# RG-LRU blocks: VectorE's forward scan placed ahead of the next block's convolution

**Trace summary.** The page is one execution under the profiler, slowest core; times in us unless marked ns, Lnnn a source line. Parts: engine busy times, 40 slices in busy tenths (PEclk is TensorE's granted clock), DMA queues, the critical chain, the costliest instruction groups (busy, mean ns, idle before and its releaser), DMA issues.

```text
span 2733.3 us, 39975 instructions
## 1 busy us (share of the span) xinstructions
PE 2617.6 (96%) x14730; PEld 2533.4 (93%) x14730; DVE 1640.1 (60%) x3056; ACT 666.5 (24%) x1016; POOL 698.2 (26%) x395
## 2 busy tenths in 40 slices
PE   7999999899999999999999889789999999999998
PEld 4999999899999999999998778689999999999997
DVE  5878778458567567567586777855433343442444
ACT  5323223232101001001044544423110110110113
POOL 0221211222222222222223322422222232222321
PEclk9999999999999999999999999899999999999999
DMA  6422222312222222222222101121111111111111
GB/s 235 149 69 78 71 73 64 124 47 70 69 71 72 63 79 69 63 83 69 62 75 102 38 23 35 61 74 32 47 39 47 38 38 46 38 44 40 38 46 69
DMA packets 259139, 181.18 MB, mean 66 GB/s; under 512 B 9205, under 2 KB 253685, under 8 KB 258166
## 3 DMA queue, kind: packets, MB, share of 16 engines
q1 hardware_dynamic: 257924, 169.99, 20.2%
q10 hardware_dynamic: 1138, 10.21, 1.0%
HBM read 165.48 MB, written 14.69 MB: 66 GB/s over the span
## 4 chain that ended last, share of the span: by engine, by line
PE 87%; DVE 8%; issue 3%; ACT 1%; DMA 0%; ACTq 0%; DVEq 0%; POOL 0%; SPq 0%; POOLq 0%
PE psum L587 82%; PE psum L861 2%; DVE mod_sum L1227 1%; DVE work_f L1623 1%; DVE h_lo L1253 1%; DVE sumsq L1196 1%; PE mod_psum L612 1%; DVE x L1274 1%; PE psum L667 1%; DVE h_hi L1597 1%; DVE mod_sum L1222 0%; DVE s_bwd L1473 0%; PE psum L742 0%; ACT rate_f L1106 0%; PE ssq_psum L634 0%
## 5 line engine op out<-in xcount | busy, mean ns | idle before, releaser
L587 PE MATMUL psum<-h_hi,w_hi 128*128 128x384 f32 (+1 forms) x2880 | 680.8, 345 | 33.6 <-DVE h_lo L1253 23.9
L530 POOL CAST w_hi<-w_raw 128x1024 fp32r<-128x1024 f32 x184 | 193.8, 1053 | 1892.8 <-PE psum L587 1046.4
L587 PE MATMUL psum<-h_hi,w_lo 128*128 128x384 f32 (+1 forms) x2880 | 671.0, 341 | 0.0
L587 PE MATMUL psum<-h_lo,w_hi 128*128 128x384 f32 (+1 forms) x2880 | 670.0, 341 | 0.0
L587 PEld LDWEIGHTS psum<-h_hi,w_hi 128*128 128x128 f32 x2880 | 522.0, 191 | 45.7 <-issue 23.3
L587 PEld LDWEIGHTS psum<-h_hi,w_lo 128*128 128x128 f32 x2880 | 526.9, 191 | 0.0
L587 PEld LDWEIGHTS psum<-h_lo,w_hi 128*128 128x128 f32 x2880 | 526.8, 191 | 0.0
L1274 DVE SCALAR_TENSOR_TENSOR x<-psum,mod,x 128x768 f32<-128x768 f32 (+2 forms) x432 | 238.7, 611 | 478.4 <-PE psum L587 478.4
L532 POOL TENSOR_TENSOR w_lo<-w_raw,w_hi 128x1024 fp32r<-128x1024 f32 x184 | 444.9, 2418 | 14.7
L977 ACT ACTIVATE relu<-relu,bias 128x384 f32<-128x384 f32 x128 | 72.0, 610 | 1216.4 <-DVE relu L1325 1216.4
L587 PE MATMUL psum<-hid_hi,w_hi 128*128 128x384 f32 x1536 | 351.8, 336 | 2.8 <-DVE x L1274 2.8
(11 more groups left out here) (223 smaller groups left out, 1885.3 us busy)
## 6 DMA issues: line engine op xcount, KB each, us to landing
w_raw<-in_mlp_w SPq DMA_DIRECT2D x128, 512.0 KB, 3.9
mod_raw<-in_mod_w SPq DMA_DIRECT2D x160, 256.0 KB, 2.9
w_raw<-in_ab_w_in SPq DMA_DIRECT2D x24, 512.0 KB, 4.7
x_spill<-x ACTq DMA_DIRECT2D x2, 4608.0 KB, 13.9
w_raw<-in_lru_w_in SPq DMA_DIRECT2D x16, 512.0 KB, 3.9
x<-x_spill SPq DMA_DIRECT2D x2, 2880.0 KB, 9.6
x_rows<-in_x_sample SPq DMA_DIRECT2D x8, 512.0 KB, 7.5
scale_raw<-in_mod_w SPq DMA_DIRECT2D x8, 512.0 KB, 14.3
```

Of the source, the lines that this page charges most:

```text
L530: pool.tensor_copy(w_hi[:, s, :], w_raw[:, s, :]).then_inc(hi_done, 1)
L587: mm = pe.matmul(psum[:, s, c, 0:end - c * CH], w, v[:, k, c * CH:end], start=(first and n == 0 and w is hi[k] and v is in_hi), stop=(last ...
```

**Starting point.**

| | us |
|---|---|
| time, median of 3 runs | 2740.77 |
| the three runs | 2742.86, 2740.77, 2737.38 |
| span of the profiled execution | 2733.3 |
| TensorE busy | 2617.6 (96%) |
| VectorE busy | 1640.1 (60%) |
| ScalarE busy | 666.5 (24%) |
| GpSimd busy | 698.2 (26%) |
| one RG-LRU block, as 1580.30 to 1621.00 of the span | 40.7, of which TensorE 35.72 busy, VectorE 30.20, ScalarE 19.84, GpSimd 12.11 |

**Computes.**

```python
gate_in, x_in = jnp.split(h @ lru_w_in[o], 2, axis=-1)
xc = centred_dwconv(x_in, lru_conv_w[o], lru_conv_b[o])       # 4 taps
# for each direction:
r  = sigmoid(block_diag_linear(xc, wa, ba))
ig = sigmoid(block_diag_linear(xc, wx, bx))
log_a = -LRU_C * r * softplus(-lam)
a = exp(log_a)
mult = sqrt(-expm1(2.0 * log_a))
h_dir = linear_scan(a, mult * (ig * xc), h0)                  # h[t] = a[t] * h[t-1] + bx[t]
# both together:
mix = (gelu(gate_in) * (h_f + flip(h_b))) @ lru_w_out[o]
```

**Change tried.** In each loop turn VectorE's sequence was: the three-step chains of both directions; convolution of the next block; forward product; output gate of the next block; forward scan; backward product; backward scan; the rest. It becomes: the three-step chains; forward product; forward scan; convolution and output gate of the next block; backward product; backward scan; the rest. The product is followed by its own wait in both directions.

```diff
@@ -1607,16 +1607,14 @@
                     after(steps.done())
                     dve.scalar_tensor_tensor(out=work[d][:], in0=work[d][:], scalar=2.0, in1=work[d][:],
                                              op0=ALU.subtract, op1=ALU.mult).then_inc(under_root, 1)
-                if not last_block:
-                    convolution(b, 1)
                 for d in range(2):
+                    if d == 1 and not last_block:
+                        convolution(b, 1)
+                        output_gate(b, 1)
                     dve.wait_ge(root_ready, at(b, 2, d + 1))
                     dve.wait_ge(gated_ready, at(b, 2, d + 1))
                     dve.tensor_tensor(gated[d][:], work[d][:], gated[d][:], ALU.mult).then_inc(dve_step, 1)
-                    multiplied = steps.done()
-                    if d == 0 and not last_block:
-                        output_gate(b, 1)
-                    after(multiplied)
+                    after(steps.done())
                     for start, end, _row in runs:
                         step = 1 if d == 0 else -1
                         first = col(par, b + (R_LF, R_LB)[d]) if start == 0 else 0.0
```

**Estimate beforehand.** A cycle of waits closing over VectorE was to bound each block: 33 us plus 8 to 9 us of GpSimd stalls, 41 to 42.5 us, about 1 us more in each of six or seven blocks. Forecast 2747 us, range 2724 to 2764.

**Effect.** The edit hardly moved the run time (+0.22%).

| | before | after |
|---|---|---|
| time, median of 11 runs | 2740.84 us | 2746.1 us |
| lowest to highest | 2737.38 to 2744.75 us | 2743.81 to 2754.55 us |
| span of the profiled execution | 2733.3 us | 2743.5 us |
| mean RG-LRU block, L1603 of turn 0 to L1603 of turn 6, divided by six | 40.59 us | 41.83 us |
| GpSimd busy | 698.2 us | 719.0 us |

The ratio is 1.0022 with a 95% interval of 1.0014 to 1.0030: the change makes the kernel about 5 us slower. The two profiled spans differ by 10.2 us, more than the medians. Of that, 3.4 us is there before the first RG-LRU block (the first L1603 starts at 1479.95 before and 1483.32 after), 7.4 us arises over the six blocks that follow (243.51 and 250.95 us), 0.8 us in the last block, and 1.4 us is won back behind it. The first and the last of these lie outside the change, so the block time is the measure for it.

What follows compares the result with a forecast made beforehand.

Steps and rivals of the forecast that it cites:

- The cycle of one block: RG-LRU block, from one convolution's end to the next: 33 us of work plus 8 to 9 us of stalls, 41 to 42.5 us.
- the wait changes its name: TensorE's gate products: the 5.6 us wait for ScalarE's sigmoid behind the forward scan gives way to one for the convolution.
- The first term of the sum: VectorE after the convolution: output gate, backward product and scan, addition and gate product were to take 8.7 us.
- The stalls: VectorE beside GpSimd: at least three of four GpSimd operations a block fall on busy VectorE, adding 8 to 9 us.
- The way to the other side: One product falls into VectorE's exponential wait, second split misses the convolution: cycle near 38 us, kernel about 2722; faster had 0.28.

**Why the prediction was right, and where two of its terms were off.**

The main cause: putting the forward product and scan ahead of the next convolution makes TensorE wait 5.5 us a block for the convolution, where it had waited 4.7 us on average for the sigmoid behind the scan, and it puts two of VectorE's operations, the scan and the convolution, beside GpSimd's two weight subtractions, where it had been the scan alone. Cutting the subtractions shortens a block by 5.0 us in the changed order and by 2.3 us in the old one. That extra 2.7 us is more than the net loss of 1.2 us a block (40.6 to 41.8 us); with the subtractions cut in both, the changed order is the faster one, 2718.6 against 2724.7 us. With the convolution alone put back in front, and product and scan still ahead of the output gate, the kernel took 2719.4 us: the earlier scan by itself cost no time there, and what costs is the convolution's place behind it, with the wait and the stalls that this place brings. VectorE's stalls did not vanish in that kernel (it was busy 182.0 us in six blocks, against 181.2 before); they fell on operations that come behind that convolution.

- **The time and the direction.** Predicted were 2747 us and a slower kernel as the likeliest case, with a chance of 0.47; it took 2746.1 us where the kernel before took 2740.8. The cycle of one block was put at 41 to 42.5 us, and it is 41.8 us on average. That both come so close is in part luck, as the next points show.
- **That the wait changes its name.** The prediction said that TensorE would stop waiting for the sigmoid and start to wait for the convolution, which had been only about 3 us ahead. The trace after has just that: 33.0 us in six waits for the convolution, 2.7 us for the sigmoid.
- **The first term of the sum was too small.** The prediction added up the cycle as one that runs over VectorE. From the end of the convolution to ScalarE's exponential it counted VectorE's work, from output gate to last product, as 8.7 us. VectorE does take 8.8 us there (1592.59 to 1601.39), but the exponential starts at 1605.13, when ScalarE has done the last of the four sigmoids on TensorE's gate products: 12.5 us. The cycle goes over TensorE and ScalarE in this stretch, 3.8 us longer than supposed.
- **The stalls were counted too high.** At least three of GpSimd's four operations in a block (two weight subtractions, two products of input gates with the convolution's result) were to fall on a busy VectorE and stall it, 8 to 9 us in all. Two did: product and scan take 6.78 us where the prediction had 4.3 without a stall, and the stretch of the convolution, with the reading of its input out of PSUM and the bias, 11.98 where it had 9.4, together 5.1 us. The two input-gate products cost VectorE nothing: the first begins 0.56 us before the end of VectorE's last product and is itself the longer for it (3.04 us against 2.61 before), the second falls into VectorE's wait for the exponential. The addition of both directions, which took 3.21 us beside one of them before, takes 1.36.
- **The two errors have opposite signs,** +3.8 us in the path and about -3.5 in the stalls, and this is why the sum came out so close; that they cancel is luck. Of the mechanism, the new wait for the convolution and the stalls were right, and a cycle over VectorE alone was not. The second weight split did fall on the convolution, 7.64 us instead of 4.94, and cutting that subtraction alone brought it to 5.80 us and the kernel to 2732.3 us.
- **The way to the other side.** The prediction's strongest case for a faster kernel wanted the second weight split to miss the convolution and one product to fall into VectorE's wait for the exponential, with 2722 us. A product does fall there, as it asked, but the split did not miss. With the subtraction of that split cut alone the kernel took 2732.3 us, so the other collision, on the scan, would have had to go too.
- **TensorE's clock** had no term in the sum. It is a small part of the loss: of the 7.4 us that six blocks grew by, 5.6 are TensorE's idle time and 1.8 its work (213.7 to 215.5 us). Idle time before the gate products moves from the second half of them to the first, and the slower half moves with it: 4.03 and 6.40 us before, 6.67 and 4.14 us after. The slower half, 6.40 and 6.67 us, had a granted clock of 0.64 and 0.62 of 2.4 GHz, so that it ran in part at the lower level of 1.2 GHz, after TensorE had idled 5.0 and 5.5 us; the other half had 1.00. But the clock is a large part of what the other orders give. With the convolution alone put back in front, all gate products ran at 1.00 and took 8.17 us instead of 10.43, and of the 17.9 us by which six blocks were shorter than before, 11.2 were faster work and 6.7 less idle time. With the subtractions cut in both orders, 5.2 of the 8.5 us between their six blocks were TensorE's work. So in this kernel a stall that makes TensorE wait can cost, beyond its own length, part of the clock behind it.

The Trainium skill bears on the collisions: "SBUF — State Buffer", section "SBUF: two separate sides", says that VectorE and GpSimd share one port pair, that an operation of VectorE with two inputs in SBUF needs it against a GpSimd operation that reads SBUF, and that whoever starts first holds it for the whole instruction. The traces agree: a subtraction that starts behind a running scan takes 4.25 us instead of 2.34, and the small scan behind that subtraction 2.54 us instead of 0.39. They also agree for the case that it leaves out, one input in SBUF: with the convolution put back in front, the output gate's read out of PSUM, which has its other input in SBUF, takes its usual 1.34 us though it begins 0.17 us into a subtraction, and the product behind it, with both inputs in SBUF, takes 2.12 us instead of 1.34.

What stays open: how much the new order would gain with no collision at all. With the subtractions cut in both orders the changed one is 6.1 us faster; but GpSimd's input-gate products then began to fall on VectorE's last product (3.81 us instead of 1.36), so 6.1 us is what these runs show, and not a limit. Open too is how the gain of putting the convolution back divides between the shorter wait and the stalls that no longer delay the convolution, since no run has that order with the subtractions cut.

**What to carry to other kernels.**

Before an operation is moved ahead on an engine, ask who needs the one that it displaces, and how much lead that one has: here the convolution had 3 us of lead and was pushed back by 6. Sum the new cycle of waits over all engines and not over the engine that was reordered, and lay the other engines' operations of fixed release beside the new order, since a collision that was hidden can move onto the path. Of the two things that a change moves, try each alone: the scan ahead of the output gate, behind the convolution, gave 21 us. And read the granted clock of each version beside its idle time, since a wait of TensorE that is shortened can pay twice.

**What the runs showed of the hardware that was not expected.**

Stalls between VectorE and GpSimd can follow one another in a chain in which now the one and now the other loses. In the kernel after, GpSimd's cast begins 0.86 us into VectorE's forward product and takes 1.38 us, against 1.04 before; the long scan begins 0.63 us into that cast and takes 2.90 us, against 2.35 for the backward scan; the subtraction begins 0.83 us into the scan and takes 4.25 us, against 2.34; and the small scan behind it takes 2.54 us, against 0.39. The order of start decides how the loss is shared out: before, where the subtraction began 0.2 us ahead of the scan, GpSimd lost nothing (2.35 us) and the scan took 4.30 us.
